# Expert weights spread over partitions by neighbouring rows, and no drain behind a pair's output product

### What does this kernel compute?

```
h = rms_norm(x, norm_ffn[layer])
# hierarchical_moe, per token: best group, best two experts in it, gates from both softmaxes
gu  = einsum('nd,edf->nef', h, w_expert_in)           # 1024 -> 2*256 for each expert
act = silu(gu[..., :256]) * gu[..., 256:] * gates
x   = x + einsum('nef,efd->nd', act, w_expert_out)    # 256 -> 1024
```

### What does the change do?

TensorE's signal for a free output buffer is now the increment of the product itself (`pair_product`), and the wait and the extra instruction behind it are gone. In the other path the last product increments the same semaphore by two.

Expert weights are read so that partition p holds the rows `p*8 .. p*8+7` of an input matrix and `p*2, p*2+1` of an output matrix. In DRAM these are one run of 16 KB and one of 8 KB for each partition and expert, where before there were runs of 2 KB and of 4 KB. So tile k of the contraction holds the columns `p*8 + k`, and everything that meets these weights follows: the normalised tokens are written in that order, router weights and the gain of the second norm are loaded in it, and the product behind silu is written in it.

```diff
 # TensorE, in pair(); the everything path has last.then_inc(S["pair_product"], 2) in place of pair_done
                     done.then_inc(S["pair_product"], 1)
-                pe.wait_ge(S["pair_product"], l * NE + 2 * p + 2)
-                pe.nop().then_inc(S["pair_done"], 1)

 # SyncE, load_experts()
-                w_in = a["w_expert_in"][layer].rearrange("e (k p) n -> e p k n", p=P)
-                w_out = a["w_expert_out"][layer].rearrange("(q e) (f p) n -> q p (e f) n", p=P, e=2)
+                w_in = a["w_expert_in"][layer].rearrange("e (p k) n -> e p k n", p=P)
+                w_out = a["w_expert_out"][layer].rearrange("(q e) (p f) n -> q p e (f n)", p=P, e=2)
...
-                            sp.wait_ge(S["pair_done"], layer * NE // 2 + (i - 1) * (MOE_STEP // 2) + pair + 1)
+                            sp.wait_ge(S["pair_product"], layer * NE + (i - 1) * MOE_STEP + 2 * pair + 2)
...
-                            dst = by_f(s).rearrange("p e f n -> p (e f) n")
+                            dst = by_f(s).rearrange("p e f n -> p e (f n)")

 # SyncE, small loads
-                (gain_rows[16:32, :], a["norm_ffn"].rearrange("l (k p) -> (l k) p", p=P)),
+                (ffn_gain[:], a["norm_ffn"].rearrange("l (p k) -> p l k", p=P)),
...
-                    (wr[:, l, :, 0:NG], a["w_router_group"][l].rearrange("(k p) n -> p k n", p=P)),
-                    (wr[:, l, :, NG:NG + NE], a["w_router_expert"][l].rearrange("(k p) n -> p k n", p=P)),
+                    (wr[:, l, :, 0:NG], a["w_router_group"][l].rearrange("(p k) n -> p k n", p=P)),
+                    (wr[:, l, :, NG:NG + NE], a["w_router_expert"][l].rearrange("(p k) n -> p k n", p=P)),

 # VectorE, norm_dve()
             for t in range(TT):
-                eng.tensor_scalar(xn[:, t, :], x[:, t, :], rstd[:, t:t + 1], None, ALU.mult).then_inc(
-                    S["scaled"], 1)
+                to, of = xn[:, t, :], x[:, t, :]
+                if f == "ffn":
+                    to, of = to.rearrange("q (k p) -> q k p", k=KT), of.rearrange("q (p k) -> q k p", k=KT)
+                eng.tensor_scalar(to, of, rstd[:, t:t + 1], None, ALU.mult).then_inc(S["scaled"], 1)
+            eng.wait_ge(S["first_landed"], 16 * N_FIRST)

 # VectorE, the product behind silu in a pair (the everything path likewise)
-                    tt(act[:, 0, :], silu_g[:, 0, :], bank[2][:, FF:2 * FF], ALU.mult).then_inc(
+                    tt(act[:, 0, :].rearrange("q (a p) -> q a p", a=2),
+                       silu_g[:, 0, :].rearrange("q (p a) -> q a p", a=2),
+                       bank[2][:, FF:2 * FF].rearrange("q (p a) -> q a p", a=2), ALU.mult).then_inc(
                         S["pair_act_ready"], 1)
```

More of the change, by code:

```diff
@@ L142, in build @@
         hT = sb("hT", [P, KT, T])
-        gain_rows = sb("gain_rows", [32, P])
-        gainT = sb("gainT", [P, 32])
+        gain_rows = sb("gain_rows", [16, P])
+        gainT = sb("gainT", [P, 16])
+        ffn_gain = sb("ffn_gain", [P, 2, KT])
         ss = sb("ss", [P, 64])
@@ L322, in build @@
                 read[MOE[l] + m] = (("gu_done1", l * NE + 2 * pair + part + 1) if part < 2
-                                    else ("pair_done", l * NE // 2 + pair + 1))
+                                    else ("pair_product", l * NE + 2 * pair + 2))
         for c in range(8):
@@ L390, in nth, with gain_of @@
             return 2 * l + (f == "ffn")
+        def gain_of(l, f, k):
+            return ffn_gain[:, l, k:k + 1] if f == "ffn" else gainT[:, l * KT + k:l * KT + k + 1]
         def norm_act(eng, l, f):
@@ L403, in norm_act @@
                                accum_out=ss[:, t:t + 1]).then_inc(S["squared"], 1)
-            g0 = (16 if f == "ffn" else 0) + l * KT
+            eng.wait_ge(S["first_landed"], 16 * N_FIRST)
             eng.wait_ge(S["rows_turned_out"], 2)
@@ L408, in norm_act @@
                 eng.activation(hT[:, k, :], bank[k // 2][:, (k % 2) * T:(k % 2 + 1) * T], ACT.Copy,
-                               scale=gainT[:, g0 + k:g0 + k + 1]).then_inc(S["hT_act"], 1)
+                               scale=gain_of(l, f, k)).then_inc(S["hT_act"], 1)
         def moe_act(eng, l):
@@ L555, in outputs @@
                 if t == 1 and j % 2:
-                    last.then_inc(S["pair_done"], 1)
+                    last.then_inc(S["pair_product"], 2)
             def everything():
@@ L572, in everything @@
                     outputs(i, MOE_STEP - 1, 1)
-                for name, n in (("rows_turned", NE), ("pair_turned", PAIRS), ("pair_product", NE)):
+                for name, n in (("rows_turned", NE), ("pair_turned", PAIRS)):
                     skip(pe, name, n)
@@ L665, in norm_dve @@
                 eng.tensor_scalar(hT[:, k, :], bank[k // 2][:, (k % 2) * T:(k % 2 + 1) * T],
-                                  gainT[:, g0 + k:g0 + k + 1], None, ALU.mult).then_inc(S["hT_dve"], 1)
+                                  gain_of(l, f, k), None, ALU.mult).then_inc(S["hT_dve"], 1)
         def add_product(eng, l):
@@ L751, in everything @@
                                 eng.wait_ge(S[f"act_turned{t}"], l * NE + n)
-                            eng.scalar_tensor_tensor(act[:, t, :], silu_g[:, t, :],
+                            eng.scalar_tensor_tensor(act[:, t, :].rearrange("q (a p) -> q a p", a=2),
+                                                     silu_g[:, t, :].rearrange("q (p a) -> q a p", a=2),
                                                      gates[:, t, bass.ds(n, 1)],
-                                                     bank[t][:, FF:2 * FF], ALU.mult, ALU.mult).then_inc(
+                                                     bank[t][:, FF:2 * FF].rearrange("q (p a) -> q a p", a=2),
+                                                     ALU.mult, ALU.mult).then_inc(
                                                          S[f"act_ready{t}"], 1)
@@ L777, in picked_out @@
                     eng.wait_ge(S["rows_turned"], l * NE + 2 * p + g + 1)
-                    gain = gainT[:, 16 + l * KT + 4 * g:16 + l * KT + 4 * g + 4]
+                    gain = ffn_gain[:, l, 4 * g:4 * g + 4]
                     tt(picked[:, 4 * g:4 * g + 4, :], bank[g][:].rearrange("p (k n) -> p k n", k=4),
@@ L1747, in _ @@
             pe.wait_ge(S["first_landed"], 16 * N_FIRST)
-            pe.transpose(bank[4][:, 0:32], gain_rows[:, :], ident[0:32, 0:32])
+            pe.transpose(bank[4][:, 0:16], gain_rows[:, :], ident[0:16, 0:16])
             for c in range(2):
@@ L2030, in _ @@
             eng.tensor_copy(peT[:].rearrange("p a l -> p (a l)"), bank[4][:, 64:128]).then_inc(S["rows_turned_out"], 1)
-            eng.tensor_copy(gainT[:], bank[4][:, 0:32]).then_inc(S["rows_turned_out"], 1)
+            eng.tensor_copy(gainT[:], bank[4][:, 0:16]).then_inc(S["rows_turned_out"], 1)
             eng.wait_ge(S["rows_turned_out"], 2)
```

### What did one profiled run look like?

One profiled execution on the slowest core, in us unless ns is written; L12 is line 12 of the kernel. 1 busy time (PEld: TensorE's weight loads), 2 busy tenths in 40 slices (PEclk: granted clock), 3 DMA queues, 4 the chain that ended last, 5 costly groups with the idle time before them and its releaser, 6 DMA issues.

```text
span 756.2 us, 11064 instructions
## 1 busy us (share of the span) xinstructions
PE 703.8 (93%) x4618; PEld 405.5 (54%) x4618; DVE 249.5 (33%) x679; ACT 164.1 (22%) x352; POOL 67.4 (9%) x52
## 2 busy tenths in 40 slices
PE   7999997989979999998999899999999879999996
PEld 4464454544733333435888688876644744333332
DVE  2228676321431111203344754433441332111101
ACT  2012434421111111213323342111110201112111
POOL 0011111000010000000001321201220010000000
PEclk9999999999889999999999999999999899999999
DMA  8979323005239999999005060060053527999971
GB/s 300 279 205 389 114 103 112 0 1 185 94 110 396 395 395 394 393 393 386 31 20 203 0 225 2 6 220 3 1 201 98 202 85 287 397 396 396 393 269 57
DMA packets 76993, 153.77 MB, mean 203 GB/s; under 512 B 13456, under 2 KB 15120, under 8 KB 76816
## 3 DMA queue, kind: packets, MB, share of 16 engines
q1 hardware_dynamic: 74096, 142.57, 52.4%
q0 software_dynamic: 2848, 10.49, 3.7%
HBM read 149.90 MB, written 3.15 MB: 202 GB/s over the span
## 4 chain that ended last, share of the span: by engine, by line
PE 78%; DVE 8%; issue 7%; ACT 4%; DMA 2%; POOL 1%; SPq 0%; DVEq 0%; ACTq 0%; POOLq 0%
PE bank L606 15%; PE bank L984 11%; PE bank L1767 9%; PE bank L629 8%; PE bank L591 7%; PE bank L1040 4%; PE bank L1106 4%; PE bank L1932 3%; PE bank L583 2%; ACT work L1672 2%; PE bank L492 1%; DMA work<-token_rows,slot_token 1%; PE bank L995 1%; PE bank L1894 1%; DVE work L2230 1%
## 5 line engine op out<-in xcount | busy, mean ns | idle before, releaser
L606 PE MATMUL bank<-ring,work 128*64 128x512 f32 x512 | 116.6, 608 | 9.2 <-PE bank L629 7.3
L984 PE MATMUL bank<-hT,ring 128*128 128x256 f32 x384 | 91.2, 393 | 2.5 <-DVE work L1314 2.5
L606 PEld LDWEIGHTS bank<-ring,work 128*64 128x64 f32 x512 | 39.8, 140 | 84.8 <-issue 84.8
L984 PEld LDWEIGHTS bank<-hT,ring 128*128 128x128 f32 x384 | 73.4, 195 | 14.5 <-DVE work L1314 3.4
L1767 PE MATMUL bank<-ring,hT 128*128 128x512 f32 (+1 forms) x192 | 79.6, 569 | 1.0 <-DVE hT L665 1.0
L785 DVE TENSOR_TENSOR work<-work,bank 128x256 f32<-128x256 f32 x16 | 6.7, 421 | 206.9 <-ACT work L436 206.9
L629 PE MATMUL bank<-ring,work 128*64 128x512 f32 x256 | 58.5, 598 | 1.4 <-ACT work L438 1.4
L591 PE MATMUL bank<-work 128*128 128x512 f32 x128 | 57.8, 594 | 1.4 <-ACT work L442 1.4
L1767 PEld LDWEIGHTS bank<-ring,hT 128*128 128x128 f32 x192 | 36.0, 192 | 37.4 <-issue 34.4
L367 POOL TENSOR_TENSOR rstd<-rstd,const 128x2 f32<-128x2 f32 (+4 forms) x10 | 17.7, 1772 | 269.3 <-DVE rstd L357 261.5
L629 PEld LDWEIGHTS bank<-ring,work 128*64 128x64 f32 x256 | 17.0, 136 | 39.9 <-issue 38.0
(11 more groups left out here) (307 smaller groups left out, 815.3 us busy)
## 6 DMA issues: line engine op xcount, KB each, us to landing
ring<-in_w_expert_in SPq DMA_DIRECT2D x32, 2048.0 KB, 16.8
ring<-in_w_expert_out SPq DMA_DIRECT2D x16, 2048.0 KB, 18.2
ring<-in_w_in_odd SPq DMA_DIRECT2D x8, 2048.0 KB, 18.4
ring<-in_w_in_even SPq DMA_DIRECT2D x5, 2048.0 KB, 10.5
ring<-in_w_out_even SPq DMA_DIRECT2D x2, 2048.0 KB, 15.4
ring<-in_w_out_odd SPq DMA_DIRECT2D x2, 2048.0 KB, 8.6
token_rows<-work POOLq DMA_DIRECT2D x2, 1024.0 KB, 5.4
ring<-in_w_in_even SPq DMA_DIRECT2D x1, 1120.0 KB, 6.2
```

The costliest lines, as they stand in the source:

```text
L606: done = pe.matmul(bank[2][halves[e], :], picked[:, kt, halves[e]], by_k(slots[e])[:, kt, :], start=(kt == 0), stop=(kt == KT - 1))
L984: last = pe.matmul(bank[b % 2][:, 0:T], by_k(n % SLOTS)[:, k, p * P:(p + 1) * P], hT[:, k, :], start=(k == 0), stop=(k == KT - 1))
```

### What were the times without the change?

| | |
|---|---|
| median of three runs | 756.0 us |
| profiled execution, its own time | 757.96 us |
| its span in the trace | 756.2 us |
| TensorE matmul busy | 703.8 us (93%) |
| VectorE, ScalarE, GpSimd busy | 33%, 22%, 9% |
| chain that ended last: L606, L629, L591 | 15%, 8%, 7% |
| input weights of experts, issue to landing | 16.8 us, 32 loads |
| output weights of experts, issue to landing | 18.2 us, 16 loads |
| bytes moved by DMA | 153.77 MB |
| granted TensorE clock, mean | 0.974 |

### What did the forecast say?

The prediction took TensorE to bound the expert stages. From 756.0 us it subtracted 5.5 for the drain and added 0.7 for the normalisation, giving 751.2; it predicted 751.0 us, between 746.5 and 755.5.

### Did it help?

New time over old: 0.9911, so faster.

The changed kernel took 751.56 us (median of 20 executions, 747.77 to 757.47), the kernel before 757.6 us beside it. The ratio is 0.9911, with a 95% interval of 0.9888 to 0.9934. In a second comparison it was 0.9944 (0.9915 to 0.9973). So the change gains between a half and one per cent. Executions over 1.5% above the fastest of their kernel, which also show a lower clock, are left out of the ratios and mean clocks. A ratio need not be the quotient of the two medians. The first profiled execution of the changed kernel took 748.31 us and spans 746.5 us; its difference of 9.7 us to the span before is larger than the 6 us between the medians, so spans are compared here stage by stage and times by ratios.

The account below looks back on a forecast made before the run.

Parts of the forecast that it names:

- the drain: Between expert pairs, TensorE's wait for the previous output product: 7.3 us idle in 14 places, of which some 5.5 us go.
- the norm: Normalisation on the path: four operations add 1.9 us if the stepped read is slow, somewhat under one chance in two; counted 0.7.
- the six boundaries across a branch: Pair boundaries across the loop's branch: each keeps about 0.3 us of idle time, six together about 1.8 us.
- Weights must keep pace: Expert stages: weights need 17.2 us a pair, TensorE 16.4; a 3 us faster TensorE alone would catch up with input tiles.
- The rate of longer runs: Expert weight transfers: reading neighbouring rows gives about 420 GB/s, 16.2 us a pair, restoring the lead but buying no time itself.
- Reordering costs little: VectorE: the stepped expert product stays near 421 ns; the normalisation may lose its fast form, counted at 0.7 us.
- The way to a slower kernel: Expert stages: long runs delay row gathers, about 0.7 us at each of 14 pairs; 762 us; over 1% slower, chance 0.05.

### Why the number came out right, and which steps did not

**The main cause.** TensorE sets the length of the expert stages, and without the drain it goes from one expert pair to the next without emptying: a pair lasts 15.48 us for 16.0 to 16.7 us. From the start of one pair's output product to the start of the next pair's input product it took 58.48 us in all at the 14 boundaries of the kernel before and takes 48.73 us now, 9.75 us less. The two stages together shorten from 265.0 to 256.9 us in one profile and 256.1 us in another. With the whole change but the old, contiguous norm the kernel took 746.5 us beside 757.65 us before, ratio 0.9865, and 0.9896 in a repeat. The stepped norm that the new order needs takes back about half, 1.5 us by its own length, and the rest goes with a lower granted clock: with it the kernel took 752.2 us on that chip, ratio 0.9944, and 751.56 us and 0.9911 in the first comparison.

**Direction right, size right by luck, as two errors cancel.** 751.0 us was forecast and 751.56 us measured, within the range of 746.5 to 755.5. The forecast had 5.5 us for the drain and 0.7 us for the norm. The runs give 9.75 us for the drain, and for the norm 5.7 us between the medians with and without its steps. The forecast also started from 756.0 us, the median of three executions, where 20 gave 757.6 us.

**The drain was sized too small.** The step was: only the idle time shown ahead of the input product, 7.3 us, can go, and the six boundaries across a branch keep 0.3 us each. Two things were wrong. No boundary keeps anything: the distance is 3.48 or 3.49 us at all 14, inside the loop, across its branch and outside it. And the idle column understates the drain: the distance from output product to next input product fell by 0.68 us where 0.50 us of idle was shown, by 1.14 us where 0.98 us was, and by 9.75 us over all 14 where 7.3 us was. The profile's page says that the ends of matmuls are modelled; distances between starts don't depend on them, and they should have been used.

**Weights must keep pace: right.** The forecast was that the last input tiles came about 2 us ahead of need and that a faster TensorE alone would catch up with them. With the drain left out alone, TensorE waited 3.8 us in three places for input tiles, and the distances between products fell by 3.8 us in all and not by 9.75. With the new order alone, the rate was 426 GB/s and the expert stages were as long as before (266.2 us for 265.0). So the second part buys no time by itself and makes the first worth more. The rate of longer runs was estimated at 420 GB/s and measured at 421 to 429. The Trainium skill, page "DMA: Bandwidth & Descriptors", section "Where 436 GB/s comes from", puts the ceiling on the side of the on-chip memory at 435 GB/s; the 429 GB/s of the best slice lies below it and agrees. The same section has loads from DRAM bound at about 358 GB/s by the DRAM side; on this one core they moved 429, and the measurement decides.

**Reordering costs little: right for the product, wrong for the norm.** The product behind silu takes 422 ns with steps and 421 ns without. The norm's stepped read takes 1.14 us for 0.75, between the fast form and the two-input one at 1.22. That is 1.5 us on the path for four operations, near the 1.9 us to which the forecast gave somewhat under one chance in two and which it entered as 0.7. The Trainium skill, page "SBUF — State Buffer", section "Door 1: The DMA port swizzle", says that accesses pay when each crosses to a new line of 16 bytes; the norm reads one number in every 32 bytes and did slow down, so this trace agrees in direction.

**The missing step: the clock.** No step of the forecast looked at TensorE's granted clock, and the time follows it. Of the changed kernel's executions the two at a mean clock of 0.973 took 747.8 and 748.3 us, twelve at 0.966 took 750.3 to 752.3, and six at 0.955 to 0.958 took 756.1 to 757.5. The kernel before took 756.1 to 758.5 us at 0.973 and 761.1 at 0.966. So at the same clock the change gains 8 to 11 us, where 9.75 us for the drain less 1.5 us for the norm make 8.2; the median gains 6, as the changed kernel mostly runs at a lower clock.

The lower clock goes with the late norm. The kernel before with only the stepped norm took 763.75 us for 756.28, and with an equally long norm without steps 761.65: 5.4 to 7.5 us for 1.5 to 1.9 us on the path. The mean granted clock fell from 0.975 to 0.963 and 0.967 in them, and it was 0.964 to 0.965 in the changed kernel, 0.973 to 0.974 when its norm was made contiguous again. Between 560 and 640 us, around the second layer's norm and router, the profiles show 0.94 to 0.98 with the short norm and 0.89 to 0.91 with a late one. In the trace of before TensorE had just run filler products (matmuls whose results nobody reads), idled 1.6 us for the norm, and then worked on small products with pauses; 4 to 5 us after the norm its clock was at the lower of its two levels, 1.2 GHz, for about 7 us. With the late norm it idles 2.4 us first.

**What stays open.** Every kernel with a late norm had the lower mean clock, on each chip used, and every kernel with the short norm and the full filler kept it; where kernels differ by the norm alone, the late one lost more time than the norm got longer. How the one brings the other is not shown, and not even that it acts where the norm is. In the profile of the kernel before with only the stepped norm, 6.4 of 6.9 us of extra span lie ahead of the first stepped operation, in instructions that are the same as before, at a clock of 0.93 for 0.98; with the equally long norm without steps the extra time lies behind it. Filling the extra idle time with seven more filler products changed neither (752.62 us, clock 0.966), so that idle stretch alone isn't the trigger. Taking seven away from the kernel before cost 9 us and the clock fell to 0.963, but that kernel's profile also has a pause of 3.0 us for which it shows no releaser. The clock also falls in other stretches that differ from execution to execution, and the mean clocks are those of whole executions. Together the two parts gain some 7 us more than the two alone add up to; the late tiles of the drain alone explain 5.9 us of it, by the distances between starts, and about 1 us stays open.

**The way to a slower kernel did not open.** The forecast's fear was that the longer runs of weights hold up the gathers of token rows, and that TensorE waits for rows at each pair. Gathered rows land later among long runs, 9.9 us after issue for 7.5, but from the third pair on they are issued 22 to 30 us ahead of their use, and the wait for them is 5.3 us as before, all of it at the start of the stages.

### What carries over to other kernels?

Price a drain by the distance between the starts of the products on either side, not by the idle time that is shown, and then ask whether the transfers have the lead to feed the faster engine: if not, make them faster in the same change, since either part alone may show little or a loss. When a change puts an operation of VectorE later on the path of TensorE near stretches of small products, compare the granted clock over many executions, not only the path: here 1.5 to 1.9 us of lateness went with a loss of 5.4 to 7.5 us. Then look in the trace for where the clock fell, as it need not be behind the change. A forecast that lands on the number should still be taken apart, as two wrong sizes can cancel.

### What did the runs show that was not expected?

- Kernels whose norm was longer by 0.39 or 0.47 us, four times, were slower by 5.4 to 7.5 us and had 0.8 to 1.2 points less of granted clock; in one profile most of this lay ahead of the norm.
- Seven matmuls of filler fewer ahead of each norm made the kernel 1.06% slower, with a pause of 3.0 us behind the first expert stage, in the one profile taken, that no semaphore explains.
- Steps cost nothing in the two-input product with an operand in PSUM (422 ns for 256 elements) and half as much again in the one-input operation (1.14 for 0.75 us).
- With long runs, issuing two input tiles took SyncE 0.93 us, for up to 7.98 us before.
